# Expert stage of an encoder layer: prompt products of gate and up in one block, ten raw and five split buffers, splits three chunks ahead, no loop

## The edit

The number of raw buffers goes from eight to ten and of split pairs from six to five, in the same memory; a split pair (`ehi`, `elo`) of 16 KB per partition becomes two raw buffers. Splits are issued three chunks ahead rather than four. The prompt product of gate moves behind the sample product of up, directly ahead of the prompt product of up; the wait for the prompt's transposed tokens and `silu(e, i, 1)` move with it. The loop over the two middle groups is written out by Python, since twelve chunks no longer go into ten buffers evenly. Two semaphores of the top-k part are folded into others, and the first expert's chunk 3 is split in the body rather than ahead of it.

```diff
-    NER, NES = 8, 6
+    NER, NES = 10, 5
...
-        [RING + SLOT * i for i in range(3)] + [HT + SLOT * i for i in range(3)] + [LATE_RAW + SLOT * i for i in range(2)])]
+        [RING + SLOT * i for i in range(3)] + [HT + SLOT * i for i in range(3)] + [LATE_RAW + SLOT * i for i in range(2)]
+        + [W + SLOT * 2, W + SLOT * 5])]
...
-    def raw_slot(i, j):
-
-        return (NCH * i + j) % NER
+    def raw_slot(e, j):
+
+        return (NCH * e + j) % NER
+
+    def split_slot(e, j):
+
+        return (NCH * e + j) % NES
...
-    AHEAD = 4
+    AHEAD = 3
...
-        with eng.Fori(1, GROUPS - 1) as g:
+        for g in range(1, GROUPS - 1):
...
-            wait_lo(sp, 0, 3)
-            for j in (6, 7):
-                load_expert(sp, 0, 0, j)
+            sp.wait_ge(x_lo, 2)
+            for j in range(6, NER):
+                load_expert(sp, 0, j)
...
-                act.wait_ge(er_loaded[raw_slot(i, j)], 16 * (NCH * PACK // NER * g + (NCH * i + j) // NER + 1))
+                act.wait_ge(er_loaded[raw_slot(e, j)], 16 * ((NCH * e + j) // NER + 1))
                 wait(act, mm5, NCH * e + j - NES + 1)
-                nc.scalar.activation(ehi[j % NES][:], eraw[raw_slot(i, j)][:], ACT.Copy).then_inc(e_hi, 1)
+                nc.scalar.activation(ehi[split_slot(e, j)][:], eraw[raw_slot(e, j)][:], ACT.Copy).then_inc(e_hi, 1)
...
-                    if j == 4:
+                    if j == 7:
                         silu(e, i, 1)
-                    if j == 7:
                         for b in range(2):
                             hidden_hi(e, b)
...
-            hi(0, 0, 0, 3)
...
-            lo(0, 0, 3)
...
                 for j in range(0, NPH):
                     wait_lo(pe, e, j)
-                    sample(i, j, xs)
+                    sample(e, i, j, xs)
                 if not before:
                     prompt_rows(0)
-                if i == 0:
-                    pe.wait_ge(xp_cp, g + 1)
-                prompt(i, GATE)
 
                 wait(pe, y_rdy, 2 * e)
                 for j in range(NPH, 2 * NPH):
                     wait_lo(pe, e, j)
-                    sample(i, j, xs)
-                prompt(i, UP)
+                    sample(e, i, j, xs)
+                if i == 0:
+                    pe.wait_ge(xp_cp, g + 1)
+                prompt(e, i, GATE)
+                prompt(e, i, UP)
```

More of the change, by code:

```diff
@@ L1664, in kernel_body @@
     eraw = [at(f"eraw{i}", [P, DR, D], F32, place) for i, place in enumerate(
-        [RING + SLOT * i for i in range(3)] + [HT + SLOT * i for i in range(3)] + [LATE_RAW + SLOT * i for i in range(2)])]
+        [RING + SLOT * i for i in range(3)] + [HT + SLOT * i for i in range(3)] + [LATE_RAW + SLOT * i for i in range(2)]
+        + [W + SLOT * 2, W + SLOT * 5])]
     ehi = [at(f"ehi{i}", [P, DR, D], F32R, place) for i, place in enumerate(
-        [WB, HT + 3 * SLOT, WB + 18432] + [W + SLOT * i for i in range(3)])]
+        [WB, HT + 3 * SLOT, WB + 18432] + [W + SLOT * i for i in range(2)])]
     elo = [at(f"elo{i}", [P, DR, D], F32R, place) for i, place in enumerate(
-        [WB + SLOT, HT + 4 * SLOT, WB + 18432 + SLOT] + [W + SLOT * i for i in range(3, 6)])]
+        [WB + SLOT, HT + 4 * SLOT, WB + 18432 + SLOT] + [W + SLOT * i for i in range(3, 5)])]
     assert WB + 18432 + 2 * SLOT <= RING and 6 * SLOT <= 51200
@@ L1715, in kernel_body, with load_expert @@
     NPH = NCH // 3
-    def raw_slot(i, j):
-        return (NCH * i + j) % NER
-    def load_expert(sp, e, i, j):
+    def raw_slot(e, j):
+        return (NCH * e + j) % NER
+    def split_slot(e, j):
+        return (NCH * e + j) % NES
+    def load_expert(sp, e, j):
         rows = slice(DR * P * (j % NPH), DR * P * (j % NPH + 1))
         w = (w_eg, w_eu, w_ed)[j // NPH]
-        sp.dma_start(eraw[raw_slot(i, j)][:], w[bass.ds(e, 1), rows, :].rearrange("a (k p) n -> p (a k) n", p=P)).then_inc(
-            er_loaded[raw_slot(i, j)], 16)
+        sp.dma_start(eraw[raw_slot(e, j)][:], w[bass.ds(e, 1), rows, :].rearrange("a (k p) n -> p (a k) n", p=P)).then_inc(
+            er_loaded[raw_slot(e, j)], 16)
     tk = sem("topk_step")
@@ L1824, in _ @@
             for c in range(2):
-                load_expert(sp, 0, 0, c)
+                load_expert(sp, 0, c)
             sp.wait_ge(acc_step, 4 * KD)
-            load_expert(sp, 0, 0, 2)
+            load_expert(sp, 0, 2)
             sp.wait_ge(mm4, N4)
             for c in (3, 4, 5):
-                load_expert(sp, 0, 0, c)
+                load_expert(sp, 0, c)
         @block.gpsimd
@@ L2192, in kernel_body @@
     packed = sem("prompt_rows_packed")
-    cols_ready = sem("topk_columns")
-    lists_ready = sem("lists_reversed")
     prompt_tr = sem("prompt_lists_transposed")
@@ L2254, in body @@
                         sp.sem_inc(sp_passed, 1)
-                        load_expert(sp, e + jn // NCH, (i + jn // NCH) % PACK, jn % NCH)
-            wait_lo(sp, 0, 3)
-            for j in (6, 7):
-                load_expert(sp, 0, 0, j)
+                        load_expert(sp, e + jn // NCH, jn % NCH)
+            sp.wait_ge(x_lo, 2)
+            for j in range(6, NER):
+                load_expert(sp, 0, j)
             run_experts(sp, body)
@@ L2301, in body @@
                         pool.wait_ge(e_hi, NCH * e + jn + 1)
-                        nc.gpsimd.tensor_tensor(elo[jn % NES][:], eraw[raw_slot(i, jn)][:], ehi[jn % NES][:].bitcast(F32),
+                        nc.gpsimd.tensor_tensor(elo[split_slot(e, jn)][:], eraw[raw_slot(e, jn)][:], ehi[split_slot(e, jn)][:].bitcast(F32),
                                                 ALU.subtract).then_inc(e_lo_p, 1)
@@ L2403, in lo @@
                 dve.wait_ge(e_hi, NCH * e + j + 1)
-                nc.vector.tensor_tensor(elo[j % NES][:], eraw[raw_slot(i, j)][:], ehi[j % NES][:].bitcast(F32),
+                nc.vector.tensor_tensor(elo[split_slot(e, j)][:], eraw[raw_slot(e, j)][:], ehi[split_slot(e, j)][:].bitcast(F32),
                                         ALU.subtract).then_inc(e_lo_d, 1)
@@ L2476, in _ @@
             nc.vector.tensor_scalar(tok_i[H1:LROWS, :], list_i[H1:LROWS, ::-1], float(NP_ + HALF_S), None, ALU.add)
-            nc.vector.tensor_copy(back_v[H1:LROWS, :], list_v[H1:LROWS, ::-1]).then_inc(lists_ready, 1)
+            nc.vector.tensor_copy(back_v[H1:LROWS, :], list_v[H1:LROWS, ::-1]).then_inc(merging, 1)
             for r in range(ROUNDS_P // 2):
@@ L2481, in _ @@
             nc.vector.tensor_copy(merge[:], bank[4][:, 0:4 * NEXP]).then_inc(merging, 1)
-            dve.wait_ge(merging, 1)
+            dve.wait_ge(merging, 2)
             va, ia, vb, ib = (merge[:, NEXP * n:NEXP * (n + 1)] for n in range(4))
@@ L2485, in _ @@
             nc.vector.tensor_tensor(diff[:], ia, ib, ALU.subtract).then_inc(merging, 1)
-            dve.wait_ge(merging, 2)
+            dve.wait_ge(merging, 3)
             nc.vector.tensor_tensor(diff[:], diff[:], take[:], ALU.mult).then_inc(merging, 1)
-            dve.wait_ge(merging, 3)
+            dve.wait_ge(merging, 4)
             nc.vector.tensor_tensor(idx_c[0][:], diff[:], ib, ALU.add).then_inc(merging, 1)
-            dve.wait_ge(merging, 4)
+            dve.wait_ge(merging, 5)
             nc.vector.tensor_copy(ig_cur[0][:], idx_c[0][:, 0:1]).then_inc(first_index, 1)
@@ L2510, in _ @@
             nc.vector.tensor_copy(gates_c[1][:], bank[4][:, P:P + NEXP])
-            nc.vector.tensor_copy(idx_wc[:], bank[4][:, P + NEXP:P + 2 * NEXP]).then_inc(cols_ready, 1)
+            nc.vector.tensor_copy(idx_wc[:], bank[4][:, P + NEXP:P + 2 * NEXP])
             dve.wait_ge(e_lo_d, 1)
@@ L2555, in hidden_prompt_turned, with sample @@
                 ins.then_inc(h_tr, 1)
-            def sample(i, j, tokens):
-                wh, wl = ehi[j % NES], elo[j % NES]
+            def sample(e, i, j, tokens):
+                wh, wl = ehi[split_slot(e, j)], elo[split_slot(e, j)]
                 sums = sums_s(i, j // NPH)
@@ L2567, in sample, with prompt @@
                 ins.then_inc(mm5, 1)
-            def prompt(i, phase):
+            def prompt(e, i, phase):
                 sums = sums_p(i, phase)
                 for k in range(KD):
-                    rows = eraw[raw_slot(i, NPH * phase + k // DR)]
+                    rows = eraw[raw_slot(e, NPH * phase + k // DR)]
                     t = hid_p[:, k, :] if phase == DOWN else xpT[k // KH][:, k % KH, CAP_P * i:CAP_P * (i + 1)]
@@ L2610, in body @@
                         pe.wait_ge(h_lo, 3 * e + 2)
-                    sample(i, j, hid)
+                    sample(e, i, j, hid)
                     if j == 2 * NPH + 2 and after and nxt == 0:
@@ L2614, in body @@
                 pe.wait_ge(h_lo, 3 * e + 3)
-                prompt(i, DOWN)
-            pe.wait_ge(lists_ready, 1)
+                prompt(e, i, DOWN)
+            pe.wait_ge(merging, 1)
             for at_col, rows, r0 in ((0, list_v, 0), (1, tok_i, 0)):
@@ L2631, in _ @@
             pe.wait_ge(packed, 2)
```

(3 more changed lines are left out.)

## The program it belongs to

```python
def expert_choice_ffn(h, w_router, w_gate, w_up, w_down):      # D = F = 1024, 16 experts, fp32
    t = h.reshape(n_tok, D)
    aff = jax.nn.softmax((t @ w_router).astype(jnp.float32), axis=-1)
    cap = max(1, EC_CAPACITY * n_tok // N_EXPERTS)              # 32 for the prompt, 128 for the sample
    gate, idx = lax.top_k(aff.T, cap)
    xe = jnp.take(t, idx, axis=0)
    hid = jax.nn.silu(jnp.einsum("ecd,edf->ecf", xe, w_gate)) * jnp.einsum("ecd,edf->ecf", xe, w_up)
    ye = jnp.einsum("ecf,efd->ecd", hid, w_down) * gate[..., None].astype(h.dtype)
    out = jnp.zeros_like(t).at[idx.reshape(-1)].add(ye.reshape(-1, D))
```

## The kernel as it stood

| what | value |
|---|---|
| time, median of three runs | 2335.91 us |
| the profiled execution's own time | 2336.5 us |
| its span in the profile | 2334.8 us |
| PE busy | 2239.1 us (96% of the span) |
| DVE, ACT, POOL busy | 1085.4, 907.2, 486.8 us |
| PE busy, 1778 to 1824 us (expert stage) | 46.0 of 46.0 us |
| DVE, ACT, POOL busy in the same stretch | 28.85, 27.86, 22.52 us |
| DMA share, bandwidth in the same stretch | 0.83, 299 GB/s |

### Its profile

How to read it: one execution, slowest core, us unless ns; L and a number is a source line. 1 busy time by engine, 2 the same in 40 slices (tenths; PEclk the granted TensorE clock), 3 DMA queues, 4 the chain that set the end, 5 groups by cost and what they waited for, 6 DMA issues and landing times. The chain is left out here.

```text
span 2334.8 us, 34182 instructions
## 1 busy us (share of the span) xinstructions
PE 2239.1 (96%) x13633; PEld 1773.9 (76%) x13633; DVE 1085.4 (46%) x1494; ACT 907.2 (39%) x1416; POOL 486.8 (21%) x296
## 2 busy tenths in 40 slices
PE   7999999999999999999999999969999999999998
PEld 5877766666788888888887878857777776777775
DVE  5444445544532332000116453585666565665663
ACT  6434343434510001211112123335656565656563
POOL 0011110110300000000000001423554454455443
PEclk9999998999999999999999999979999999999999
DMA  6300000001011111222326566547887887788875
GB/s 198 109 28 28 19 28 19 19 19 55 1 46 36 36 37 58 82 81 82 97 71 200 166 198 207 173 161 267 318 303 275 303 321 257 294 296 315 300 282 167
DMA packets 192904, 347.38 MB, mean 149 GB/s; under 512 B 12929, under 2 KB 124289, under 8 KB 192257
## 3 DMA queue, kind: packets, MB, share of 16 engines
q1 hardware_dynamic: 181792, 314.02, 38.6%
q0 software_dynamic: 10368, 31.46, 4.7%
q10 hardware_dynamic: 608, 0.00, 0.0%
HBM read 302.46 MB, written 42.99 MB: 148 GB/s over the span
## 5 line engine op out<-in xcount | busy, mean ns | idle before, releaser
L2404 DVE TENSOR_TENSOR elo<-eraw,ehi 128x2048 fp32r<-128x2048 f32 x143 | 376.4, 2658 | 226.6 <-ACT ehi L2327 226.5
L2327 ACT ACTIVATE ehi<-eraw 128x2048 fp32r<-128x2048 f32 x189 | 358.7, 1923 | 186.6 <-DMA eraw<-in_w_eu 132.4
L2302 POOL TENSOR_TENSOR elo<-eraw,ehi 128x2048 fp32r<-128x2048 f32 x47 | 226.3, 4814 | 378.0 <-ACT ehi L2327 378.0
L2565 PE MATMUL bank_pair<-ehi,tokens_hi_lo 128*128 128x512 f32 x1024 | 285.3, 396 | 6.6 <-issue 6.6
L2565 PEld LDWEIGHTS bank_pair<-ehi,tokens_hi_lo 128*128 128x128 f32 x1024 | 191.6, 190 | 58.2 <-issue 19.8
L1400 PE MATMUL bank_pair<-hT_hi,whi 128*128 128x512 f32 (+1 forms) x576 | 204.0, 354 | 1.2 <-PEq L1190 1.2
L1401 PE MATMUL bank_pair<-hT_lo,whi 128*128 128x512 f32 (+1 forms) x576 | 204.0, 354 | 0.0
L1402 PE MATMUL bank_pair<-hT_hi,wlo 128*128 128x512 f32 (+1 forms) x576 | 203.7, 354 | 0.0
L981 PE MATMUL bank_pair<-hT_hi,whi 128*128 128x512 f32 (+1 forms) x528 | 202.0, 383 | 0.0
L982 PE MATMUL bank_pair<-hT_lo,whi 128*128 128x512 f32 (+1 forms) x528 | 189.2, 358 | 0.0
L983 PE MATMUL bank_pair<-hT_hi,wlo 128*128 128x512 f32 (+1 forms) x528 | 188.9, 358 | 0.0
(11 more groups left out here) (302 smaller groups left out, 4104.9 us busy)
## 6 DMA issues: line engine op xcount, KB each, us to landing
eraw<-in_w_eg SPq DMA_DIRECT2D x64, 1024.0 KB, 7.9
eraw<-in_w_eu SPq DMA_DIRECT2D x64, 1024.0 KB, 8.5
eraw<-in_w_ed SPq DMA_DIRECT2D x64, 1024.0 KB, 8.4
raw<-in_w_in SPq DMA_DIRECT2D x64, 512.0 KB, 4.2
scratch_g<-sig SPq DMA_DIRECT2D x24, 640.0 KB, 3.4
sig<-scratch_g SPq DMA_DIRECT2D x24, 512.0 KB, 3.6
wbr<-in_w_bc SPq DMA_DIRECT2D x16, 384.0 KB, 4.4
xt<-in_x SPq DMA_DIRECT2D x10, 512.0 KB, 4.3
```

What stands on the lines that cost most here:

```text
L2302: nc.gpsimd.tensor_tensor(elo[jn % NES][:], eraw[raw_slot(i, jn)][:], ehi[jn % NES][:].bitcast(F32), ALU.subtract).then_inc(e_lo_p, 1)
L2327: nc.scalar.activation(ehi[j % NES][:], eraw[raw_slot(i, j)][:], ACT.Copy).then_inc(e_hi, 1)
L2404: nc.vector.tensor_tensor(elo[j % NES][:], eraw[raw_slot(i, j)][:], ehi[j % NES][:].bitcast(F32), ALU.subtract).then_inc(e_lo_d, 1)
L2565: ins = nc.tensor.matmul(sums[:, a, :], t, w[:, kk, 512 * a:512 * a + 512], start=(k == 0 and n == 0), stop=(k == KD - 1 and n == 2))
```

## Expected

The prediction took PE to bound the expert stage: 26 us of new waits for chunk 10 minus 6 us from the loop made the kernel about 20 us slower, 2356 us, with 2341 to 2368 as the range.

## Measured

New time over old: 1.0243, so slower.

The changed kernel takes 2393.4 us (median of four runs, 2386.67 to 2397.52) against 2335.31 us for the kernel before in the same session: a ratio of 1.0243, interval 1.023 to 1.0256, thus 58 us slower. The profiled execution took 2395.1 us, its span is 2393.4 us, 58.6 us more than before.

What follows compares the result with a forecast made beforehand.

Steps and rivals of the forecast that it cites:

- The wait for chunk 10: Down phase of each of 16 experts: PE waits some 1.6 us for GpSimd's rest of chunk 10, 26 us in all.
- The doubt about GpSimd's span: If GpSimd's split is done before PE wants it, only the loop's gain stays, about 2329 us; faster was given 0.10.
- The loop: Loop's second turn: writing it out removes PE's 4.96 us stand and slow matmuls behind it, about 6 us back, once.
- the loads: Chunk 10's load, issued in the joint block, lands near 1745.2, just ahead of 1746.22: tight, but should add nothing.
- one wait appears in every expert: Down phase: the only new PE wait is for chunk 10, some 1.6 us in each of 16 experts, 26 us.
- the time moves only by waits of PE: Expert stage: PE is busy without a gap and runs the same matmuls, so only vanishing or appearing waits count.
- first expert's wait for its prompt copy: First expert: this wait goes behind up as well; called small and left out of the sum.

## Afterwards

### Why the prediction was wrong

The kernel became slower, as forecast, but by 58 us and not by 20. The main cause is that splits go three chunks ahead instead of four. Behind ScalarE's splits of the hidden rows and of the next tokens then stands chunk 10, whose rest GpSimd makes in 4.6 us, where chunk 11 stood before, whose rest VectorE makes in 2.3 us. With splits three ahead as the only change to the old kernel the time is 2361.6 us, 26 us longer; with the whole change, but the rest of chunk 10 made by VectorE, it is 2324.55 us.

**The wait for chunk 10 was right, mechanism and size.** The prediction had a wait of 1.6 us for this chunk in each of 16 experts, 26 us; the trace has 1.4 us in fifteen and 0.46 in the last expert, 21.8 us.

**The doubt about GpSimd's span did not matter.** The forecast allowed that a GpSimd split is really done before its record ends. PE starts at 1863.33 us on a GpSimd split whose recorded end is 1863.27. The Trainium skill, "Perfetto Trace Analysis", section "GPSIMD Engine Instruction", says to treat a GpSimd instruction's span in a profile as unreliable; here the recorded end agrees to 0.06 us with when PE was released.

**The loop and the loads were right.** Writing out the loop was to give back 6 us, and the loads were to come in time. PE's stand of 4.96 us at the loop's second turn is gone, and the slow matmuls behind it (12.47 us for 48, against about 11.24), 6.2 us in all. ACT's splits hardly wait for loads: 9.0 us for gate chunks.

**The step that failed is "one wait appears in every expert".** The forecast gave PE one new wait in each expert, for chunk 10, and none elsewhere. It followed chunk 10 as far as PE and stopped; what else waits behind that split it put at nothing, without a reason. The late GpSimd split does more: it now runs beside VectorE's splits, and of two such splits the one that starts second gets almost nothing done until the other ends (a VectorE split takes 2.28 us alone and 4.99 or 6.66 beside GpSimd). So the scatter index that VectorE writes behind them is late, ACT's output copy waits up to 8.2 us for it, and so do the splits behind that copy. The Trainium skill, "SBUF — State Buffer", section "SBUF: two separate sides", tells of one pair of ports that VectorE with two SBUF inputs and GpSimd hold as an exclusive lock; the trace agrees, as such a VectorE split ended 2.1 to 2.2 us after GpSimd's, about its 2.28 us alone.

Two reorderings make this lateness reach PE, and the forecast passed over what they do to chunk 6. Three ahead, GpSimd issues the gather of the next expert's tokens ahead of its split of chunk 6, where four ahead it came behind; that gather waits for an index from VectorE. In the kernel before:

```profile
1775.97 4.63 POOL L2302 TENSOR_TENSOR elo<-eraw,ehi 128x2048 fp32r<-128x2048 f32 x1 [9.70 <-ACT ehi L2327]
1780.75 2.88 POOL L2269 DMA_INDIRECT x_rows_s<-scratch_t,idx_gather_s  x1 [0.16 <-issue]
```

And the prompt product of gate, now behind up, leaves 3.6 us less work in front of up, so PE wants chunk 6 sooner. PE then waits for chunk 6 in ten experts, seven times 1.9 us and three times 6.36 us (where two gathers are issued): 32.3 us. The changed kernel with only the gather put behind chunk 6 takes 2349.18 us, and these waits are gone; with only the gate's prompt product put back it takes 2366.57 us, and three waits of 2.6 us are left.

**The clock was left out.** The forecast held that the time moves only by waits of PE. But behind all three waits of 6.36 us and four of the seven of 1.9 us PE's granted clock falls. In windows of the changed kernel, the 24 products behind a wait for chunk 6 (us, PE busy, granted clock, DMA share, GB/s): after waits of 6.36, 6.36 and 1.90 us.

```profile
1743.52:1751.02 7.50, 7.50 (x28) 0.75 0.01 2
...
2150.71:2159.38 8.67, 8.67 (x28) 0.64 0.00 0
2045.10:2050.84 5.74, 5.74 (x28) 1.00 0.00 0
```

The first two are a mixture of the half level (1.2 GHz) and the full one (2.4 GHz); the third, behind a wait of 1.90 us, is all at full speed. Over the seven that lost speed, and against 5.73 us, this costs 12.7 us. The kernel before showed it already: behind the stand at the loop's second turn, 48 products took 12.47 us at a granted clock of 0.89.

**A gain was left out too.** Prompt products use 32 columns of PE and sample products 128. In the chains of the kernel before and of the changed one, gate and up of one expert:

```profile
1761.41 11.10 PE bank_pair L2565 x48
1772.51 3.59 PE bank_pair L2575 x64
1776.10 11.10 PE bank_pair L2565 x48
1787.20 3.59 PE bank_pair L2575 x64
```

```profile
1777.52 21.98 PE bank_pair L2565 x96
1799.50 7.04 PE bank_pair L2575 x128
```

The same 96 and 128 matmuls take 29.38 us in four blocks and 29.02 us in two: 0.36 us for each expert, 5.8 us in all. With the gate's prompt product put back, the four blocks take 29.38 us again.

| term | forecast, us | measured, us |
|---|---|---|
| waits for chunk 10 | +26 | +21.8 |
| waits for chunk 6 | none | +32.3 |
| slow matmuls behind seven of them | none | +12.7 |
| PE starting up again behind 26 waits (3.04 us for twelve matmuls, else 2.73) | none | about +8 |
| loop | -6 | -6.2 |
| two blocks instead of four | none | -5.8 |
| first expert's wait for its prompt copy | small | -1.2 |
| sum | +20 | about +62 (expert stage: +60.9, span: +58.6) |

From the first expert product to the end of the span the profiles show 763.75 us before (from 1571.05) and 824.61 after (from 1568.79), 60.9 us more, which the sum meets to 1 us. The span grew by less, as these products began 2.3 us earlier; in the six kernels measured they began anywhere between 1567.9 and 1572.4 us. The about 8 us for starting up are an estimate, one down phase's difference taken for all waits.

### What to carry to other kernels

A lookahead is an order as much as a distance: shortening it by one chunk changes which work stands behind which on every engine, so write out the new order of each engine before summing waits. When work moves on an engine that is off the critical path, follow it through all that waits for it, the small index copies too, until the chain ends or reaches the bottleneck. And ask which other engine's work it will newly run beside.

### What the runs showed of the hardware

Beside each other, GpSimd's and VectorE's splits do not share time: the one that starts second takes about its own time after the first's end (VectorE's 2.1 to 2.2 us, against 2.28 alone; GpSimd's 4.4 us, against 4.6). VectorE's 143 splits took 376.4 us before and 461.9 us after, at the same 2.29 us each when alone; with chunk 10 on VectorE all 159 took 380.6 us. GpSimd's second gather took 3.0 us in the changed kernel, beside a VectorE split, and 0.96 us with splits three ahead as the only change, beside none.

PE's clock fell behind four of seven waits of 1.9 us and, with the gate's prompt product put back, behind two of three of 2.6 us, but behind none of 1.4 us: with the gather moved behind chunk 6, the stretch from 1600 to 2300 us, with fifteen such waits, was at a granted clock of 1.00. Why some waits of the same length cost speed and others do not stays open.

Going over between products of 128 and of 32 columns costs about 0.18 us a time (0.36 us saved for two fewer). The Trainium skill, "TensorEngine Tiling (Array Packing)", section "Key Properties", says that changing the tiling mode drains TensorE; the saving fits that, though no run here parts a drain from other causes.
